# First feed-forward layer in two phases, the first with one Strassen level, on eight cores of a Trainium2

## The diff under test

The first FFN becomes two phases. In phase one, 22 steps n (11 pairs of weight tiles, value and gate in turn) each compute a 256 x 1024 block of weights times the latent tokens as a 2 x 2 block product in seven products of half the depth and half the tokens (one Strassen level, Winograd's form): the four sums of token blocks (`t_sum`) and their parts are made once, the four sums of weight blocks (`s_sum`) in each step, and seven sums on VectorE (`c11` to `c21`) put the result together. The context chunk keeps the plain product. silu(a) * b is stored to a DRAM scratch `u_d`. In phase two the output projection reads it back, chunk by chunk, and sums all 22 tiles in PSUM; the weights `f1_out` are loaded three times. The second norm of a chunk and the first input projections stand between the projection steps of the next chunk (`mixed`). The modulations move to VectorE, with one buffer, four to a step.

```diff
-            for g in range(1, PAIRS):
-                hidden(2 * g)
-                project(g - 1)
-                if g < PAIRS - 1:
-                    hidden(2 * g + 1)
+        NS, NE, NU = 9, 8, 7
+        STEP_OF = (0, 1, 3, 4, 5, 6, 7)
+        B_ORDER = {0: 1, 1: 2, "ctx": 3, 2: 4, 3: 5, 5: 6, 4: 7, 6: 8}
+        def ada_load(sp, n):
...
+            sp.wait_ge(ada_mul, ADA_A + n)
+            sp.dma_start(ada_w[:, :], w_ada[UNITS[n][0] - DK]).then_inc(ada_in, 16)
+        def product(pe, n, i):
+            step = STEP_OF[i]
+            pe.wait_ge(s_lo_s, NE * n + i + 1)
+            if n == 0:
+                pe.wait_ge(b_lo_s, B_ORDER[i])
+            elif i == 0:
+                pe.wait_ge(p1_s, n)
+            else:
+                pe.wait_ge(u_s, NU * (n - 1) + (0, 1, 4, 6, 2, 5, 7)[i])
+            hi, lo = s_of(n, i)
+            for k in range(4):
+                last = split3(pe, bank[:, i], (hi[:, k], lo[:, k]), (b_hi[i][:, k], b_lo[i][:, k]), k == 0, k == 3)
+            last.then_inc(p_mm, 1)
+        def first_tensor(pe):
+            for n in range(H):
+                product(pe, n, 0)
+                product(pe, n, 1)
+                context_product(pe, n, 0)
+                for i in range(2, 7):
+                    product(pe, n, i)
+                context_product(pe, n, 1)
...
+        def first_vector(dve):
...
+            for n in range(H):
+                def unit(i):
+                    if n in UNIT_WINDOWS:
+                        ada_unit(dve, 4 * (n - 1) + i)
+                if n and n % 2 == 0:
+                    times_ctx(n - 1)
+                unit(0)
+                if n:
+                    s_low(dve, n, 3)
+                    s_low(dve, n, 4)
+                c11(n)
+                unit(1)
+                if n:
+                    for e in (5, 6, 7):
+                        s_low(dve, n, e)
+                if n + 1 < H:
+                    for i in range(4):
+                        s_sum(dve, n + 1, i)
+                unit(2)
+                if n + 1 < H:
+                    s_low(dve, n + 1, 0)
+                u2(n)
+                u4(n)
+                c12(n)
+                if n + 1 < H:
+                    s_low(dve, n + 1, 1)
+                unit(3)
+                u3(n)
+                c22(n)
+                if n + 1 < H:
+                    s_low(dve, n + 1, 2)
+                c21(n)
...
+        Y_STEPS = [(0, mh, j) for j in range(FJ) for mh in range(2)]
+        Y_STEPS += [(c, mh, j) for c in (1, 2) for mh in range(2) for j in range(FJ)]
+        def y_product(pe, s):
+            c, mh, j = Y_STEPS[s]
...
+            pe.wait_ge(y_w_lo, s + 1)
+            pe.wait_ge(y_u_lo, e + 1)
+            for i in range(4):
+                m = 4 * mh + i
...
+                last = split3(pe, bank[:, Y_BANKS[c][m], 0:w],
+                              (w2_hi[:, s % 4, i * P:(i + 1) * P], w2_lo[:, s % 4, i * P:(i + 1) * P]),
+                              (u_hi[e % 2][:, 0:w], u_lo[e % 2][:, 0:w]), j == 0, j == FJ - 1)
...
         def _(pe):
-            norm_step(pe, n1, 0)
+            n1_sum(pe, 0)
             shift_tensor(pe)
-            ffn_tensor(pe)
+            for q in (1, 2):
+                n1_sum(pe, q)
+            first_tensor(pe)
...
         def _(dve):
...
-            for n in range(NCH):
-                pre_vector(dve, n1, n)
+            for k in range(DK):
+                n1_scale(dve, 0, k)
+            b_low(dve, 0)
+            b_low(dve, 1)
+            for q in (1, 2):
+                for k in range(DK):
+                    n1_scale(dve, q, k)
+            b_low(dve, "ctx")
+            b_low(dve, 2)
+            t_sum(dve, 3)
+            t_sum(dve, 5)
+            b_low(dve, 3)
+            t_sum(dve, 4)
+            b_low(dve, 5)
+            b_low(dve, 4)
+            for e in range(RING, NE):
+                s_low(dve, 0, e)
+            t_sum(dve, 6)
+            b_low(dve, 6)
```

More of the change, by code:

```diff
@@ L115, in kb @@
             return arena + n * 1024
[L118 to L139, removed]
@@ L141, in build @@
-        ADA_C_FIRST = 4 * DK
-        ADA_C_PASSES = [(0, 0, 5 * DK), (0, 1, 5 * DK), (1, 0, DK), (1, 1, DK)]
-        ADA_C_STEPS = [(i, t) for i, (_, _, tiles) in enumerate(ADA_C_PASSES) for t in range(tiles)]
+        cond_all = [put("cond_latent", [P, D], F32, at=kb(24)), put("cond_context", [P, D], F32, at=halves_at)]
+        cond_one = cond_all[1]
+        cond_col = put("cond_col", [P, DK, 2], F32, at=kb(28))
+        shift_w = put("shift_w", [P, 4, D], F32, at=kb(48))
+        shift_rows = put("shift_rows", [2, D], F32, at=kb(16))
@@ new lines, in build @@
+        ada_a_w = put("ada_a_w", [P, 4, D], F32, at=kb(32))
+        ada_a_junk = put("ada_a_junk", [P, 2, D], F32, at=kb(0))
+        B_AT = [(16 * i, 16 * i + 8) for i in range(6)] + [(96, 172)]
+        b_hi = [put(f"b_hi{i}", [P, 4, BANK], F32R, at=kb(hi)) for i, (hi, _) in enumerate(B_AT)]
+        b_lo = [put(f"b_lo{i}", [P, 4, BANK], F32R, at=kb(lo)) for i, (_, lo) in enumerate(B_AT)]
+        bc_hi = put("bc_hi", [P, DK, CTX], F32R, at=kb(180))
+        bc_lo = put("bc_lo", [P, DK, CTX], F32R, at=kb(188))
@@ new lines, in build @@
+        x_11, x_12, x_21, x_22 = (put(f"x_{n}", [P, 4, BANK], F32, at=kb(at))
+                                  for n, at in (("11", 80), ("12", 88), ("21", 96), ("22", 172)))
+        x_ctx = put("x_ctx", [P, DK, CTX], F32, at=kb(64))
+        t_12 = put("t_12", [P, 4, BANK], F32, at=kb(148))
+        t_34 = put("t_34", [P, 4, BANK], F32, at=kb(156))
+        n1_sq = put("n1_sq", [P, 4, BANK], F32, at=kb(112))
+        n1_r = put("n1_r", [P, 2, BANK], F32, at=kb(164))
+        n1_rc = put("n1_rc", [P, CTX], F32, at=kb(198))
@@ new lines, in build @@
+        w1_raw = put("w1_raw", [P, 2, 2, DK, P], F32, at=kb(104))
+        comb = put("comb", [P, 4, 4, P], F32, at=kb(120))
+        RING = 5
+        RING_AT = (144, 128, 132, 136, 140)
+        s_hi = [put(f"s_hi{i}", [P, 4, P], F32R, at=kb(RING_AT[i])) for i in range(RING)]
+        s_lo = [put(f"s_lo{i}", [P, 4, P], F32R, at=kb(RING_AT[i] + 2)) for i in range(RING)]
+        p1_f, u2_f, u3_f, u4_f = (put(f"{n}_f", [P, BANK], F32, at=kb(at))
+                                  for n, at in (("p1", 148), ("u2", 150), ("u3", 152), ("u4", 154)))
@@ new lines, in modulation, with ada_a_tile @@
+        def modulation(dve, out, w, by, junk):
+            dve.tensor_tensor_reduce(out=junk, in0=w, in1=by, scale=1.0, scalar=0.0, op0=ALU.mult, op1=ALU.add,
+                                     accum_out=out).then_inc(ada_mul, 1)
+        def ada_a_tile(dve, k):
+            if k == 0:
+                dve.wait_ge(cond_silu, 3)
+            dve.wait_ge(ada_a_in[k // 2 % 2], 32 * (k // 4 + 1))
+            for c in range(2):
+                if 2 * k + c >= 2:
+                    dve.wait_ge(ada_mul, 2 * k + c - 1)
+                modulation(dve, mods[:, 1, k, c:c + 1], ada_a_w[:, k % 4], cond_all[c][:, :], ada_a_junk[:, c])
@@ L377, in ada_gains @@
             last.then_inc(gains_done, 1)
[L379 to L389, removed]
@@ L492, in norm_sum @@
                 pe.wait_ge(q.rooted, n - 1)
+            if n < 2 and k == 0:
+                claim_norm(pe, n)
             pe.matmul(bank[:, norm_bank(q, n), 0:w], ones[:, :], norm_sq(q, n, k)[:, 0:w], start=(k == 0),
                       stop=(k == DK - 1)).then_inc(q.stat, 1)
-        def norm_step(pe, q, n):
-            for k in range(DK):
-                norm_sum(pe, q, n, k)
         def norm_square(act, q, n, k):
@@ L558, in norm_add @@
             c = q.steps[n][1]
-            eng.wait_ge(q.x_in[c], 16)
+            again, loads = x_again[c]
+            eng.wait_ge(again, 16 * (loads + 1))
             eng.wait_ge(q.scaled, n * DK + k + 1)
-            eng.tensor_tensor(res[c][:, k], res[c][:, k], xin[c][:, k], ALU.add).then_inc(q.added[k % 2], 1)
-        def pre_vector(dve, q, n, before=lambda k: None):
-            for k in range(DK + 2):
-                if k < DK:
-                    before(k)
-                if k >= 2:
-                    norm_low(dve, q, n, k - 2)
-                if k < DK:
-                    norm_scale(dve, q, n, k)
@@ new lines, in norm_add @@
+            eng.tensor_tensor(res[c][:, k], res[c][:, k], xin[c][:, k], ALU.add).then_inc(q.added, 1)
+        n2 = Norms("n2", room1, [(kind, c) for c in range(len(CHUNKS)) for kind in ("post", "pre")], 0, 1)
+        NCH, N2_STEPS = len(CHUNKS), len(n2.steps)
+        H = FJ
+        NS, NE, NU = 9, 8, 7
+        STEP_OF = (0, 1, 3, 4, 5, 6, 7)
+        LAST_USE = (2, 2, 3, 4, 5, 6, 8, 8)
+        S_AT = (None, None, 3, 0, 2, 1, None, None)
+        B_ORDER = {0: 1, 1: 2, "ctx": 3, 2: 4, 3: 5, 5: 6, 4: 7, 6: 8}
@@ new lines, in build @@
+        T_SUMS = {3: 1, 4: 3, 5: 2, 6: 4}
+        N1 = ("first", "ctx", "second")
+        x_in = [sem(f"x_in{p}") for p in range(3)]
+        x_again = [(x_in[0], 2), (x_in[1], 1), (x_in[2], 2)]
```

(263 more changed lines are left out.)

908 lines of the change are left out of this document (377 added, 531 removed).

## The program it belongs to

```python
def ffn_sublayer(x, g_pre, g_post, shift, scale, gate, w_in, w_out):
    h = modulate(rmsnorm(x, g_pre), shift, scale)
    a, b = jnp.split(h @ w_in, 2, axis=-1)          # w_in: 1024 x 5632
    y = (jax.nn.silu(a) * b) @ w_out                # w_out: 2816 x 1024
    return x + 0.5 * gate[:, None, :] * rmsnorm(y, g_post)

m_lat = jnp.split(jax.nn.silu(c) @ w_ada[l] + b_ada[l], 9, axis=-1)   # the modulations
h_lat, h_ctx = ffn_sublayer(h_lat, ...), ffn_sublayer(h_ctx, ...)     # the first FFN, same weights
a_lat = modulate(rmsnorm(h_lat, norm_pre[l, 1]), m_lat[3], m_lat[4])  # the second norm
y_lat, y_ctx = token_mixing(a_lat, a_ctx, ...)                        # attention and linear attention
# then: residual, second FFN for the latent tokens
```

## Baseline

| what | value |
|---|---|
| time, median of 3 runs | 1476.29 us (1472.67 to 1504.26) |
| the profiled execution, its own time | 1475.34 us |
| its span on the slowest core | 1473.2 us (others from 1461.1) |
| PE busy | 1377.5 us (93%), 6858 matmuls |
| DVE, ACT, POOL busy | 676.2 (46%), 487.6 (33%), 180.1 us (12%) |
| DMA | 140.87 MB, mean 96 GB/s |
| landing of a 512 KB load of modulation weights (`ada_b_w`), median | 4.4 us |

### Its profile

One profiled execution on the slowest core, in us unless ns is written; L12 is line 12 of the kernel. 1 busy time (PEld: TensorE's weight loads), 2 busy tenths in 40 slices (PEclk: granted clock), 3 DMA queues, 4 the chain that ended last, 5 costly groups with the idle time before them and its releaser, 6 DMA issues. The chain is left out here.

```text
span 1473.2 us, 16547 instructions; the slowest of 8 cores (1461.1 to 1473.2 us)
## 1 busy us (share of the span) xinstructions
PE 1377.5 (93%) x6858; PEld 1135.6 (77%) x6858; DVE 676.2 (46%) x946; ACT 487.6 (33%) x737; POOL 180.1 (12%) x156
## 2 busy tenths in 40 slices
PE   4699999999999999999999999999989898887997
PEld 1188888888888888888888888875677776776785
DVE  2679623224251423324251423358853226546785
ACT  3362122131322222131322211136552325536674
POOL 0023012121212212121112100020011001000000
PEclk9899999999999999999999999999999998878899
DMA  8734222231213223231213210232120000226692
GB/s 238 244 117 156 91 72 87 72 87 57 88 64 101 71 63 95 66 92 58 93 57 95 70 30 29 86 115 97 58 89 1 1 15 1 115 87 216 239 326 90
DMA packets 45050, 140.87 MB, mean 96 GB/s; under 512 B 4784, under 2 KB 7216, under 8 KB 42032
## 3 DMA queue, kind: packets, MB, share of 16 engines
q1 hardware_dynamic: 30144, 112.02, 23.2%
q10 hardware_dynamic: 14832, 27.79, 6.3%
HBM read 139.27 MB, written 0.52 MB: 95 GB/s over the span
## 5 line engine op out<-in xcount | busy, mean ns | idle before, releaser
L61 PE MATMUL bank<-a_hi,w_hi 128*128 128x512 f32 (+1 forms) x1056 | 375.8, 356 | 0.8 <-DVE w_lo L619 0.8
L62 PE MATMUL bank<-a_lo,w_hi 128*128 128x512 f32 (+1 forms) x1056 | 374.0, 354 | 0.0
L63 PE MATMUL bank<-a_hi,w_lo 128*128 128x512 f32 (+1 forms) x1056 | 373.6, 354 | 0.0
L824 DVE TENSOR_TENSOR res<-res,bank 128x512 f32<-128x512 f32 (+1 forms) x240 | 143.3, 598 | 172.2 <-PE bank L63 170.1
L61 PEld LDWEIGHTS bank<-a_hi,w_hi 128*128 128x128 f32 x1056 | 199.7, 189 | 29.2 <-DVE w_lo L619 1.0
L63 PEld LDWEIGHTS bank<-a_hi,w_lo 128*128 128x128 f32 x1056 | 199.6, 189 | 27.9
L62 PEld LDWEIGHTS bank<-a_lo,w_hi 128*128 128x128 f32 x1056 | 199.7, 189 | 27.7 <-issue 0.2
L450 POOL TENSOR_TENSOR ada_c_w<-ada_c_w,ada_c_cond 128x512 f32<-128x512 f32 x96 | 126.8, 1321 | 577.1 <-DMA ada_c_w<-in_w_ada 534.4
L61 PE MATMUL bank<-u_hi,w_hi 128*128 128x512 f32 (+1 forms) x528 | 191.7, 363 | 1.5 <-DVE res L824 0.8
L62 PE MATMUL bank<-u_lo,w_hi 128*128 128x512 f32 (+1 forms) x528 | 186.7, 354 | 0.0
L63 PE MATMUL bank<-u_hi,w_lo 128*128 128x512 f32 (+1 forms) x528 | 186.5, 353 | 0.0
(11 more groups left out here) (306 smaller groups left out, 1823.3 us busy)
## 6 DMA issues: line engine op xcount, KB each, us to landing
ada_c_w<-in_w_ada ACTq DMA_DIRECT2D x96, 256.0 KB, 2.7
w_raw<-in_f_in SPq DMA_DIRECT2D x44, 512.0 KB, 4.0
g_raw<-in_f_in SPq DMA_DIRECT2D x11, 2048.0 KB, 14.0
w_raw<-in_f_out SPq DMA_DIRECT2D x22, 512.0 KB, 3.6
g_raw<-in_f_out SPq DMA_DIRECT2D x11, 1024.0 KB, 9.7
ada_b_w<-in_w_ada SPq DMA_DIRECT2D x13, 512.0 KB, 4.4
res<-in_x_t SPq DMA_DIRECT2D x2, 2048.0 KB, 13.8
ada_a_w<-in_w_ada SPq DMA_DIRECT2D x8, 512.0 KB, 5.8
```

What stands on the lines that cost most here:

```text
L61: pe.matmul(acc, w[0], x[0], start=start, stop=False)
L62: pe.matmul(acc, w[0], x[1], start=False, stop=False)
L63: return pe.matmul(acc, w[1], x[0], start=False, stop=stop)
L824: ins = dve.tensor_tensor(y, y, acc, ALU.add)
```

## Expected

The prediction took TensorE to bound the kernel, so removed matmuls shorten it one for one if their feeders keep pace: 1476 - 60 + 21 + 8 + 8 + 3 - 6 = 1450 us, range 1422 to 1494.

## Timing with the edit

The kernel now needs 3.1% more time.

The changed kernel took 1574.27 us in the median of 4 runs (1514.7 to 1671.42), beside 1490.28 us for the kernel before (1472.67 to 1506.45). The ratio is 1.0309, 95% interval 1.0257 to 1.0362. The medians hold executions in which one die ran at a lower clock; the ratio leaves them out.

A forecast was written before the change was run, and what follows sets the result against it.

The forecast's parts named there:

- 84 wide matmuls for 96, -60 us over 22 pairs: Hidden products: seven products need 84 wide matmuls per pair of weight tiles in place of 96, 264 fewer in all, -60 us.
- The start, +21 us: First pair of weight tiles: squares of all chunks and operands made one after the other end it near 126 us, +21 us.
- The modulation loads that leave VectorE no slack, +8: Hidden pairs: single-buffered modulation loads, four per 24.8 us pair at 4.4 us landing each, leave VectorE almost no slack, +8 us.
- The rest, +8 and +3 for the projection and -6 for the norm that gets hidden: After the hidden products: context-chunk weight reloads +8 us, bank turns +3, the second norm partly hidden -6.
- Weight reloads in the context projection, +8: Second projection, context chunk: weights are reloaded every 1.44 us, estimated at +8 us.
- bank turns, +3: Turns of banks, a smaller term estimated at +3 us.
- The strongest way to slower: VectorE's 28 us per pair stalls TensorE some 3 us in 20 pairs; DMA-bound context stage, 15 us; about 1510 us; slower 0.15.
- the +5 us for the projection and the norm woven into it: Projection and second norm: weight reloads +8 us, bank turns +3 and the partly hidden norm -6, taken together.

## Looking back

### Why the prediction of a 2 per cent gain was wrong

The forecast was 1450 us; the kernel became 3.1% slower (ratio 1.0309, interval 1.0257 to 1.0362). The forecast for the hidden products held within 5 us; what was wrong is the projection with the norm in it.

Main cause: in the projection of chunks 1 and 2 TensorE stands still at the matmuls that sum the squares for the norms, because ScalarE makes each square only behind a conversion (of the hidden values for the step after next) that waits, for want of a third slot, for the projection step that runs. The waits are 38.5 us in the trace of core 2, 36.8 on core 0. Removing them shortened the stretch from the first projection step to the last score block of the linear attention by 46 to 55 us: with the sums moved one step later it took 516.8 us in place of 562.9, with a third slot and no change of TensorE's, ScalarE's or VectorE's order 513.5, with both 508.0. What hangs on the waits beyond their own length (a restart after each, a clock of 0.88 in chunk 2 where both edits leave 0.93) was not measured apart. On one chip both edits brought the ratio to the kernel before from 1.0483 to 1.0055.

Point by point, on core 0, whose span grew from 1468.4 to 1503.3 us (both profiled executions with full clock in the hidden products). The bounds of the first pair of weight tiles, before and after (the second line of each is the start of the second pair):

```profile
72.17 0.79 PE L61 MATMUL bank<-a_hi,w_hi 128*128 128x512 f32 x1
105.34 0.50 PE L61 MATMUL bank<-a_hi,w_hi 128*128 128x512 f32 x1 [1.45 <-DVE w_lo L619]
...
77.40 0.79 PE L61 MATMUL bank<-b_hi,s_hi 128*128 128x512 f32 x1
121.28 0.40 PE L61 MATMUL bank<-b_hi,s_hi 128*128 128x512 f32 x1
```

- *84 wide matmuls for 96, -60 us over 22 pairs: right.* In a full stream a pair took 27.56 us before (two halves of 13.78); after the first one it now takes 25.1 (527.3 / 21), where 24.8 were reckoned.
- *The start, +21 us: nearly right, 18.7.* The forecast had the first pair end near 126 us; it ended at 121.3, 96.5 us more than the 24.8 us of work in it. Before, the first pair was done at 105.3 us, 77.8 more than its 27.56. The difference is 18.7. TensorE now waits there for the low parts of the token blocks, 7.8 us, and for the context's, 3.6, at a clock of 0.84.
- *The modulation loads that leave VectorE no slack, +8: 5.9 us, but not from the loads, so the size is luck.* The 21 pairs took 527.3 us for 521.4 of matmuls. TensorE waited once in them, for a weight part that VectorE made late. VectorE had stood 13.61 us for the activation of the context's condition vector, which the modulation needs once; ScalarE makes it only behind weight parts that wait for TensorE. VectorE's waits for the loads, 49 us over the whole kernel on core 2, held up no hidden product. Core 0, ScalarE, VectorE, TensorE:

```profile
282.21 1.04 ACT L357 ACTIVATE cond_context<-cond_context 128x1024 f32<-128x1024 f32 x1
283.28 1.23 DVE L343 CUSTOM_DVE_ANT_0 ada_w<-ada_w,cond_context 128x1024 f32<-128x1024 f32 x1 [13.61 <-ACT cond_context L357]
285.17 0.50 PE L61 MATMUL bank<-b_hi,s_hi 128*128 128x512 f32 x1 [3.60 <-DVE s_lo L638]
```

- These three give 35.4 us gained by the end of the hidden products; foretold were 31.
- *The rest, +8 and +3 for the projection and -6 for the norm that gets hidden: wrong.* From there to the last score block of the linear attention 491.6 us (1175.7 less 77.8 and 22 pairs of 27.56) became 562.9, +71.3 where +5 was forecast. 35.4 gained and 71.3 lost are, within a microsecond, the 34.9 us by which the core is later. With both edits the stretch took 508.0 us (on core 4; 507.3 to 510.1 on all eight), +16.4: most of the miss is the order, some 11 us are not.
- *Weight reloads in the context projection, +8, and bank turns, +3: small effects, as forecast.* With the norm taken out from between, the 44 steps of the context chunk took 67.5 us for 63.4 of matmuls, at 226 GB/s, and TensorE waited 5.4 us for banks that VectorE empties; with the norm in between, 10.9.
- *The strongest way to slower was named as VectorE's chain (28 us for a pair) and a DMA-bound context stage.* Neither happened. The outcome was on that side, from a cause that was not on the list.

The step that failed is the +5 us for the projection and the norm woven into it, measured as +71.3: work put between the steps of a full engine was counted as nearly free because the engines that do it were far from full. They were (VectorE 52% and ScalarE 42% busy in chunk 1), but the order let them do it too late. Each sum of squares stands on TensorE right behind the step that ScalarE is waiting for.

Not settled: the waits for low parts of the hidden values, 12.7 us even with both edits, fall mostly on the steps of chunk 2 in which, in the trace of the changed kernel, ScalarE waits for VectorE's scaling and VectorE then for ScalarE. With the norm and the input projections taken out from between they are 1.1 us, so they come with the weaving; no run took this exchange apart. Whether the kernel with both edits is faster than the one before where the clock holds was not measured as a ratio. The times of single cores speak for about 1%: over all executions on one chip, the cores of the kernel with both edits that kept a mean clock of 0.948 or more took 1446.0 to 1458.7 us (32 of 88, median 1450.8), those of the kernel before that kept 0.96 or more 1459.0 to 1473.8 (88 of 104, median 1465.7). That choice of cores was made after the fact.

### What to carry to other kernels

When side work is woven into the stream of a full engine, follow one item through every queue it passes: with two buffers and in-order engines, whatever is queued behind "convert the input of the step after next" starts only when the running step ends, so, as in this kernel, its consumer on the full engine must stand at least one step later, or the buffer needs a third slot. A sum of busy times cannot show this; a per-step length can, since a step with the item then grows by more than the item's own work (here 5.18 us with a sum that is waited for, 3.63 with one that is not, 2.72 without a sum) while no engine is full.

### What the runs showed of the hardware that was not expected

In several executions of the changed kernel and its variants some cores, two by two, were granted a clock of 0.81, neither of the two levels 1.00 (2.4 GHz) and 0.50 (1.2 GHz), for the stretch from about 300 to 450 us, with TensorE busy throughout; then the clock was 1.00 again with the same work. Core 0 of the kernel with both edits (third slot and sums one step later), in it and after it; then core 2 of the changed kernel and core 3 of the one with the sums later, behind the projection:

```profile
300.00:440.00 140.00, 140.00 (x653) 121.94 (x652) 95.48 (x152) 33.81 (x56) 0.00 (x0) 0.81 0.42 144
460.00:500.00 40.00, 40.00 (x212) 34.55 (x211) 32.99 (x53) 11.39 (x19) 0.00 (x0) 1.00 0.48 166
...
1131.00:1168.00 37.00, 36.44 (x199) 31.42 (x198) 5.89 (x23) 6.61 (x13) 6.79 (x16) 0.81 0.00 1
...
1362.00:1460.00 98.00, 96.28 (x377) 79.59 (x375) 69.44 (x57) 56.61 (x47) 0.00 (x0) 0.81 0.68 225
```

Cores with it between 300 and 450 us took 547.4 to 548.0 us for the 21 pairs of weight tiles behind the first, the others 527.1 to 527.3. The first profiled executions, of the kernel before and of the changed one, show 1.00 on all eight cores between 300 and 500 us; but cores 2 and 3 of the changed kernel had 0.81 for most of the time between 1130 and 1289 us, which is why they were the slowest. The Trainium skill (TensorE: Matmul & The Clock Gate, Seeing it yourself) tells of a peak-current limit at 13/16 of the clock for a whole die with three busy cores, for as long as the load lasts; the 0.81 agrees with its size, while here it ended under load and spared cores of the same die, and the profile of the kernel before shows none. Whether the kernel before meets it on the two chips of the experiments is open, as it has no profile there. The mean clocks of its cores suggest that it does so more rarely: on one chip 16 of 104 were below 0.96 (four of them, at 0.85 to 0.87, in a single execution), with 0.963 to 0.970 in its profile, and with both edits 56 of 88 were below 0.948, with 0.948 to 0.957 on the profiled cores without the 0.81. If so, part of what the change costs is this clock.
